# Exchanged PSUM banks and a new order of work around the SSD layer of a two-layer decoder trunk

## The chip, the cores and the metric

The kernel runs on one core of a Trainium2 chip. The metric is the time of one execution on the device in microseconds (us): the median of three runs. The core has five engines, each with an instruction stream of its own: PE (TensorE, matrix products), DVE (VectorE), ACT (ScalarE), POOL (GpSimd) and SP (SyncE, which here only issues DMAs). They wait for each other through semaphores. PE writes its products to PSUM, eight banks of 128 x 512 float32; DVE and ACT read them there.

## What is computed

Float32, 1024 tokens of width 1024, two residual layers, each followed by a SwiGLU network (FFN), and a last RMSNorm:

```python
def reference(x, ...):
    for layer in range(DEPTH):                # DEPTH = 2
        h = rmsnorm(x, mix_norm_w[layer])
        if layer % 2 == 0:
            x = x + attn_pool_mixer(h, ...)   # window attention beside trailing means
        else:
            x = x + ssd_mixer(h, ...)
        h = rmsnorm(x, ffn_norm_w[layer])
        x = x + swiglu(h, w_gate[layer], w_up[layer], w_down[layer])
    return rmsnorm(x, final_norm_w)

def ssd_mixer(u, w_in, ...):
    proj = u @ w_in                           # gate z | x, B, C | step sizes
    xbc = silu(causal_depthwise_conv(xbc, conv_w, conv_b))
    dt = softplus(dt_raw + dt_bias)
    A = -exp(A_log)
    y = ssd_chunked(xs, dt, A, Bm, Cm) + xs * D
    y = y * silu(z)                           # then RMSNorm over each of the 4 groups
    return y @ w_out

def swiglu(h, w_gate, w_up, w_down):
    return (silu(h @ w_gate) * (h @ w_up)) @ w_down
```

`ssd_chunked` works in 4 groups of heads and 8 chunks of 128 tokens: within a chunk a product masked by decays (exponentials of differences of running sums of dt*A), and a state that passes from chunk to chunk.

## The kernel before

Every operand of a float32 product is split into a high part (rounded, made by ACT, names in `_hi`) and the rest (`_lo`, made by POOL or DVE), and PE adds three products: hi x hi, lo x hi, hi x lo. Larger matrix products are written with seven products of half-size blocks, M1 to M7, in the manner of Strassen: POOL forms sums of weight blocks (`p_val`, `q_val`), ACT splits them (`p_hi`, `q_hi`), POOL takes the rest (`p_lo`, `q_lo`), PE multiplies (L2194 for the FFN and the projections), ACT copies some results out of PSUM (`copy_out` L1474, `q_copy` L1657) and DVE adds them up.

The stages follow each other: attention and pooling; FFN of layer 0, `ffn(0)`; the projection stage of the SSD layer, `q_stage`; four times `ssd_group`; FFN of layer 1.

In `ffn` the hidden columns go in 11 pairs, `p` = 0 to 10, products M1g to M7g for the gate and M1u to M7u for the up part. A product overwrites a bank only when the copy of what is in it has been made. Then the down product runs over 77 slices, `s` = 11 j + pair; for each one SP loads a block of hidden values and of weights, and ACT, POOL and DVE split them (`s_hi`, `s_lo`, `d_hi`, `d_lo`). In layer 0, SP also loads the columns of B and C (`bc_raw`, 512 KB each) and the first gate weights of the next stage (`wv_g`, 1 MB, through `load_q`) among these slices, and ACT and POOL split B and C (`bc_hi`, `bc_lo`, at the slices `BC_SLICES`).

`q_stage` first forms B and C of group 0 (`bc_sums` on PE) while the last token tiles are normalized, turned (`turn_T` on PE, `xn_hi` on ACT) and combined into the operands of the seven products (`turn_sums`, `turn_rests` on DVE, `turn_hi` on ACT, `turn_lo` and `turn_t4` on POOL). Then it runs 6 rounds of products, `p` = 0 to NQ-1 = 5, each with a half g and a half u, the last with g alone. Each half gives two rows, 128 channels of all tokens: ACT begins their convolution (`tap0`), DVE adds the other taps (`taps`, L3053), ACT applies SiLU (`row_silu`) and SP stores the row to memory (`store_row`). In the last round PE forms the step sizes (`dt_rows`, `folds`), DVE and ACT turn them into dt, exponentials and running sums (`step_sizes`, with `decay_sum_rows` on PE), and ACT stores the sums, from where each chunk loads them back as `mdec`, spread over the partitions.

`ssd_group` takes eight chunks. For chunk c, `token_major(c)` on PE turns B and x (L2520 to L2527), then come the state product (L2557, needs `xds` from POOL), `yoff` (L2564), and `ydiag` (L2572), which needs the mask `mdec` that ACT makes by exponentials (L1826, L1831) and DVE multiplies (L3325). Between these PE forms the gate z in 16 half products of 12 matmuls each, `z_half`, before the first chunk (`Z_BEFORE`) and behind each chunk (`Z_AFTER_CHUNK`); ACT applies SiLU to a finished pair behind chunks 1, 3 and 7.

The order is written out by hand for each engine; where the order of a kind of product differs between engines, lists such as `q_hi_order` count it.

```python
Z_BANKS = (6, 0, 1)
Z_BEFORE = {False: (0, 1, 2, 3), True: (2, 3, 4)}
Z_AFTER_CHUNK = {False: {0: (4,), 1: (5, 6), 2: (7,), 3: (8, 9), ...},
                 True: {0: (5,), 1: (6,), 2: (7,), 3: (8, 9), ...}}
SILU_AFTER_CHUNK = {1: (0, 1), 3: (2, 3), 7: (4, 5, 6)}
BC_SLICES = (17, 20)
```

## Time and profile before

| what | value |
|---|---|
| median of 3 runs | 2308.04 us (2307.09 to 2309.91) |
| the profiled execution | 2307.57 us, span 2305.8 us |
| PE busy | 2263.0 us, 98% of the span |
| DVE / ACT / POOL busy | 1303.4 / 1104.0 / 1319.5 us (57 / 48 / 57%) |
| PE's mean granted clock | 0.997 |
| DMA | 281.45 MB, mean 122 GB/s |

The page gives the sums by engine, groups of instructions and the chain of waits that ended last. The trace behind it can be asked for PE's waits by releaser, for instructions in order of time, and for the busy time of each engine in a stretch. Times in it count from the start of the span.

### The profile page before, as it was taken

What the parts mean: (1) busy time and instruction counts of PE and PEld (TensorE: products, weight loads), DVE (VectorE), ACT (ScalarE), POOL (GpSimd) and SP (SyncE); (2) the same over time, 40 slices, a digit from 0 to 9 for tenths busy, and PEclk for the clock granted to TensorE, in tenths of its full rate; (3) what the DMA queues carried; (4) which work ended last, traced back from release to release, by engine and by line L of the source; (5) the groups of instructions that cost most, each with busy time, mean ns of one, the idle gap of its engine ahead of it and who ended that gap; (6) DMA issues with size and microseconds to landing.
All of it is one profiled execution on the core that took longest, in us unless ns stands there. A gap on an engine that the chain in (4) does not pass through costs nothing.

```text
span 2305.8 us, 28957 instructions
## 1 busy us (share of the span) xinstructions
PE 2263.0 (98%) x10698; PEld 1848.2 (80%) x10698; DVE 1303.4 (57%) x1716; ACT 1104.0 (48%) x2016; POOL 1319.5 (57%) x950
## 2 busy tenths in 40 slices
PE   8999999999999999899999999999999999999998
PEld 6877878888888788778868888888878888888887
DVE  7356653333335887755558484848763333336677
ACT  4046543333333446555558373747643333333445
POOL 3234288777774654677724242424388777774654
PEclk9999999999999999999999999999999999999999
DMA  5100322323228854233245332323222323228754
GB/s 162 48 26 19 119 87 87 119 87 119 87 101 285 275 150 153 73 110 110 94 148 193 100 102 86 116 82 110 101 83 92 119 87 119 87 101 284 254 147 159
DMA packets 170807, 281.45 MB, mean 122 GB/s; under 512 B 19232, under 2 KB 104108, under 8 KB 168108
## 3 DMA queue, kind: packets, MB, share of 16 engines
q1 hardware_dynamic: 167084, 267.68, 34.5%
q10 hardware_dynamic: 3584, 11.93, 1.3%
q8 instruction: 86, 1.41, 0.3%
q14 instruction: 53, 0.43, 0.1%
HBM read 209.71 MB, written 69.86 MB: 121 GB/s over the span
## 4 chain that ended last, share of the span: by engine, by line
PE 87%; POOL 4%; DVE 4%; issue 2%; DMA 2%; ACT 1%; SPq 0%; POOLq 0%; ACTq 0%; DVEq 0%
PE ps L2194 40%; PE ps L1907 8%; PE ps L1909 8%; PE ps L1908 8%; PE ps L2284 5%; PE ps L2288 5%; PE ps L2280 5%; PE ps L2572 1%; PE ps L2564 1%; POOL p_lo L963 1%; PE ps L2557 1%; POOL p_val L989 1%; PE ps L1930 1%; POOL q_lo L1057 1%; POOL sq L1196 1%
## 5 line engine op out<-in xcount | busy, mean ns | idle before, releaser
L1042 POOL TENSOR_TENSOR s_lo<-s_val,s_hi 128x512 fp32r<-128x512 f32 x154 | 235.6, 1533 | 200.6 <-ACT s_hi L1559 200.4
L2842 DVE TENSOR_TENSOR xres<-ps,xres 128x512 f32<-128x512 f32 x132 | 90.5, 688 | 412.7 <-PE ps L2194 412.7
L938 POOL TENSOR_TENSOR w_lo<-w_raw,w_hi 128x1024 fp32r<-128x1024 f32 x50 | 119.5, 2392 | 267.4 <-ACT w_hi L1230 221.1
L963 POOL TENSOR_TENSOR p_lo<-p_val,p_hi 128x512 fp32r<-128x512 f32 x176 | 238.4, 1363 | 44.7 <-ACT p_hi L1371 33.7
L1371 ACT ACTIVATE p_hi<-p_val 128x512 fp32r<-128x512 f32 x176 | 111.0, 632 | 310.6 <-POOL p_val L989 310.6
L2194 PE MATMUL ps<-xn_hi,p_hi 128*128 128x512 f32 x704 | 189.8, 392 | 4.5 <-ACT xres L1474 4.5
L2194 PE MATMUL ps<-xn_lo,p_hi 128*128 128x512 f32 x704 | 188.9, 390 | 0.0
L2194 PE MATMUL ps<-xn_hi,p_lo 128*128 128x512 f32 x704 | 188.2, 389 | 0.0
L1559 ACT ACTIVATE s_hi<-s_val 128x512 fp32r<-128x512 f32 x154 | 97.0, 630 | 168.2 <-DMA d_val<-in_w_down 88.2
L1907 PE MATMUL ps<-xn_hi,w_hi 128*128 128x512 f32 x400 | 161.2, 403 | 4.2 <-DVE xres L3053 4.2
L2194 PEld LDWEIGHTS ps<-xn_hi,p_hi 128*128 128x128 f32 x704 | 132.0, 188 | 32.3 <-ACT p_hi L1371 5.3
L1908 PE MATMUL ps<-xn_lo,w_hi 128*128 128x512 f32 x400 | 156.7, 392 | 0.0
L1909 PE MATMUL ps<-xn_hi,w_lo 128*128 128x512 f32 x400 | 156.6, 391 | 0.0
L2194 PEld LDWEIGHTS ps<-xn_lo,p_hi 128*128 128x128 f32 x704 | 132.7, 189 | 27.8
L2194 PEld LDWEIGHTS ps<-xn_hi,p_lo 128*128 128x128 f32 x704 | 132.3, 188 | 27.6
L2280 PE MATMUL ps<-d_hi,s_hi 128*128 128x512 f32 x560 | 151.4, 390 | 1.1 <-DVE xres L2906 1.0
L2284 PE MATMUL ps<-d_lo,s_hi 128*128 128x512 f32 x560 | 150.9, 390 | 0.7 <-DVE d_lo L2894 0.7
L2288 PE MATMUL ps<-d_hi,s_lo 128*128 128x512 f32 x560 | 150.7, 389 | 0.0
L2894 DVE TENSOR_TENSOR d_lo<-rows_v,d_hi 128x512 fp32r<-128x512 f32 x108 | 116.6, 1081 | 25.1 <-ACT d_hi L1562 25.1
L1474 ACT ACTIVATE xres<-ps 128x512 f32<-128x512 f32 x132 | 77.9, 592 | 107.8 <-PE ps L2194 107.8
L1230 ACT ACTIVATE w_hi<-w_raw 128x1024 fp32r<-128x1024 f32 x48 | 50.0, 1051 | 159.9 <-PE ps L1909 154.7
L963 POOL TENSOR_TENSOR p_lo<-wv_g,p_hi 128x512 fp32r<-128x512 f32 x66 | 95.4, 1445 | 54.6 <-ACT p_hi L1371 54.6
(361 smaller groups left out, 5572.8 us busy)
## 6 DMA issues: line engine op xcount, KB each, us to landing
s_val<-hidden SPq DMA_DIRECT2D x154, 256.0 KB, 2.9
hidden<-xres SPq DMA_DIRECT2D x20, 1792.0 KB, 6.4
wv_g<-in_w_gate SPq DMA_DIRECT2D x22, 1024.0 KB, 5.1
wv_u<-in_w_up SPq DMA_DIRECT2D x20, 1024.0 KB, 5.1
d_val<-in_w_down SPq DMA_DIRECT2D x70, 256.0 KB, 4.2
rows_v<-in_w_down SPq DMA_DIRECT2D x64, 256.0 KB, 3.7
mdec<-decay_sums SPq DMA_DIRECT2D x32, 512.0 KB, 4.1
xres<-parked_x SPq DMA_DIRECT2D x24, 512.0 KB, 7.1
```

Of the source, the lines that this page charges most:

```text
L938: pool.tensor_tensor(w_lo[piece.slot][:, :], raw[piece.raw][:, :], f(w_hi[piece.slot][:, :]), ALU.subtract).then_inc(lo_done, 1)
L963: pool.tensor_tensor(p_lo[n][:, :, :], src, f(p_hi[n][:, :, :]), ALU.subtract).then_inc(p_lo_done, 1)
L1042: pool.tensor_tensor(s_lo[i][:, :], s_val[i][:, :], f(s_hi[i][:, :]), ALU.subtract)\
L1371: act.activation(p_hi[n][:, :, :], src, ACT.Copy).then_inc(p_hi_done, 1)
L1907: pe.matmul(dst, l_hi, r_hi, start=first, stop=False, skip_group_check=reopened)
L1908: pe.matmul(dst, l_hi, r_lo, start=False, stop=False, skip_group_check=reopened)
L1909: return pe.matmul(dst, l_lo, r_hi, start=False, stop=last, skip_group_check=reopened)
L2194: ins = pe.matmul(bank, l_[:, k, :], r_[:, k, :], start=first and k == 0, stop=last and k == H2 - 1, skip_group_check=reopened)
L2280: pe.matmul(banks[t_], s_hi[i][:, t_ * P:(t_ + 1) * P], d_hi[i][:, :], start=p == 0, stop=False)
L2284: pe.matmul(banks[t_], s_hi[i][:, t_ * P:(t_ + 1) * P], d_lo[i][:, :], start=False, stop=False)
L2288: pe.matmul(banks[t_], s_lo[i][:, t_ * P:(t_ + 1) * P], d_hi[i][:, :], start=False, stop=False)\
L2894: dve.tensor_tensor(d_lo[i][:, :], down_operand(DOWN[j], p, i), f(d_hi[i][:, :]), ALU.subtract).then_inc(d_lo_done, 1)
```

## The change

- **FFN:** `copy_out(1, "M5g")` and `copy_out(1, "M6g")` move ahead of the split of M7g of pair 1, in both layers.
- **Down stage of layer 0:** the loads of B and C go from slices 12 and 13 to 40 and 41, their splits from 17 and 20 to 46 and 49, and the load of `wv_g` from 26 to 62.
- **q_stage:** the banks of the two halves, of the rows, of `dt_rows`, `folds` and the running sums are exchanged. The first products of the stage wait for the add of tile 2 in place of tile 0. `turn_T(2)` and `turn_T(3)` come one place earlier on PE, the last tile's norm ahead of the first turn's sums on DVE. The first round's splits have a new order on ACT and on POOL. On SP a round's u load has the store of one row ahead of it in place of two. The loads of the first two pieces of group 0 are issued at the end of the stage.
- **Into group 0:** `decay_sum_rows` goes ahead of M4g; `token_major(0)` waits for `dts_v` 5 and stands ahead of `z_half` 2 to 4; the taps of the last two rows go behind the step sizes and behind `token_major(0)`; ACT splits piece 0 ahead of a copy, and POOL's second piece waits for the step sizes' end.
- **Groups 1 to 3:** two half products, 0 and 1, come ahead of the first chunk in place of 0 to 3; behind the chunks 0 to 4 come two each.

The core of the diff:

```diff
-        Z_BANKS = (6, 0, 1)
+        sums_tri, sums_T, sums_all = ps[:, 0, 0:BANK // 2], ps[:, 0, BANK // 2:], ps[:, 2, BANK // 2:]
+        def z_bank(g, n):
+            return ps[:, ((6, 0, 1) if g else (1, 0, 6))[n % 3], :]
-        Z_BEFORE = {False: (0, 1, 2, 3), True: (2, 3, 4)}
-        Z_AFTER_CHUNK = {False: {0: (4,), 1: (5, 6), 2: (7,), 3: (8, 9), 4: (10, 11), 5: (12,), 6: (13,), 7: (14, 15)},
+        Z_BEFORE = (0, 1)
+        Z_AFTER_CHUNK = {False: {0: (2, 3), 1: (4, 5), 2: (6, 7), 3: (8, 9), 4: (10, 11), 5: (12,), 6: (13,), 7: (14, 15)},
...
-            first = (2, 6)[i] if i < 2 else (2, 0, 6, 4)[(i - 2) % 4]
+            first = (6, 2)[i] if i < 2 else (6, 4, 2, 0)[(i - 2) % 4]
-            base = 4 * "gu".index(m)
+            base = 4 * "ug".index(m)
...
-        BC_SLICES = (17, 20)
+        BC_SLICES = (46, 49)
-                    if layer == 0 and s in (12, 13):
+                    if layer == 0 and s in (40, 41):
-                    if layer == 0 and s == 26:
+                    if layer == 0 and s == 62:
                         sp.wait_ge(bc_lo_done, 2)
                         load_q(0, "g")
...
                     load_q(p + 1, "g")
+                    if p:
+                        store_row(row_at(p - 1, "u", 1))
+                        store_row(row_at(p - 1, "u", 2))
                     store_row(row_at(p, "g", 1))
-                    store_row(row_at(p, "g", 2))
                     sp.wait_ge(q_lo_done, q_lo_order.count(0, p, "M4u"))
                     if p + 1 < NQ - 1:
                         load_q(p + 1, "u")
...
-                    store_row(row_at(p, "u", 1))
-                    store_row(row_at(p, "u", 2))
+                    store_row(row_at(p, "g", 2))
...
                 copy_out(1, "M1g")
+                copy_out(1, "M5g")
+                copy_out(1, "M6g")
                 p_hi_of(1, "M7g")
...
                     p_hi_of(p, "M2u")
-                    copy_out(p, "M5g")
-                    if p == 1:
-                        copy_out(p, "M6g")
+                    if p > 1:
+                        copy_out(p, "M5g")
...
                 bc_sums(0, 0, 1, range(4, NK))
+                turn_T(2)
                 bc_sums(0, 0, 2)
                 bc_sums(1, 0, 0)
-                turn_T(2)
+                turn_T(3)
                 bc_sums(1, 0, 1)
                 bc_sums(1, 0, 2)
-                turn_T(3)
...
+                last_norm()
                 turn_sums(0)
                 turn_rests(0)
-                last_norm()
...
                 if g == 0:
                     z_half(0)
+                    decay_sum_rows()
                     q_product(NQ - 1, "M4g")
                     z_half(1)
-                    decay_sum_rows()
+                    pe.wait_ge(dts_v, 5)
+                    token_major(0)
+                    z_half(2)
+                    z_half(3)
                     pe.wait_ge(taps_done, row_at(NQ - 1, "g", 1) + 1)
-                    token_major(0)
-                    pe.wait_ge(taps_done, row_at(NQ - 1, "g", 2) + 1)
-                    for i in Z_BEFORE[True]:
-                        z_half(i)
+                    z_half(4)
...
                     lo(piece(0))
-                    pool.wait_ge(q_full, q_order.count(0, NQ - 1, "M7g"))
+                    pool.wait_ge(dts_v, 5)
                 lo(piece(1))
```

How this moves instructions, at three places. ACT in pair 1 of layer 0's FFN: `p_hi7` belongs to M7g, L1474 (L1483 in the changed kernel) is `copy_out`. Before:

```order
L1371 ACTIVATE p_hi6_134<-p_val6_141 128x512 [waits sum_ready,product_full]
L1371 ACTIVATE p_hi3_135<-p_val3_142 128x512 [waits sum_ready,product_full]
L1474 ACTIVATE xres<-ps 128x512 [waits h_ready,product_full]
L1371 ACTIVATE p_hi7_136<-p_val7_143 128x512 [waits sum_ready,product_full]
L1371 ACTIVATE p_hi1_131<-wv_u_130 128x512 [waits wv_u_loaded,product_full]
L1371 ACTIVATE p_hi4_137<-wv_g_129 128x512 [waits wv_g_loaded,product_full]
L1371 ACTIVATE p_hi2_132<-wv_u_130 128x512 [waits wv_u_loaded,product_full]
L1474 ACTIVATE xres<-ps 128x512 [waits h_ready,product_full] x2
L1371 ACTIVATE p_hi5_133<-p_val5_140 128x512 [waits sum_ready,product_full]
```

The changed kernel:

```order
L1380 ACTIVATE p_hi6_134<-p_val6_141 128x512 [waits sum_ready,product_full]
L1380 ACTIVATE p_hi3_135<-p_val3_142 128x512 [waits sum_ready,product_full]
L1483 ACTIVATE xres<-ps 128x512 [waits h_ready,product_full] x3
L1380 ACTIVATE p_hi7_136<-p_val7_143 128x512 [waits sum_ready,product_full]
L1380 ACTIVATE p_hi1_131<-wv_u_130 128x512 [waits wv_u_loaded,product_full]
L1380 ACTIVATE p_hi4_137<-wv_g_129 128x512 [waits wv_g_loaded,product_full]
L1380 ACTIVATE p_hi2_132<-wv_u_130 128x512 [waits wv_u_loaded,product_full]
L1380 ACTIVATE p_hi5_133<-p_val5_140 128x512 [waits sum_ready,product_full]
```

The copies of M5g and M6g (x2) now stand with that of M1g (x3), ahead of M7g's split and the three splits of M1u, M4g and M2u.

POOL at the start of the q stage: `q_lo1` to `q_lo7` are the rests for M1 to M7, from `wv_g` for the half g and from `wv_u` for u; L1091 (L1100) are the T4 additions of `turn_t4`, L1098 (L1107) is `turn_lo3`. Before:

```order
L1057 TENSOR_TENSOR q_lo3_176<-q_val3_169,q_hi3_162 128x512
L1091 TENSOR_TENSOR t4_val_156<-t4_val_156,comb_val_153 128x4x128 x2
L1057 TENSOR_TENSOR q_lo1_172<-wv_g_129,q_hi1_158 128x512
L1091 TENSOR_TENSOR t4_val_156<-t4_val_156,comb_val_153 128x4x128 x2
L1057 TENSOR_TENSOR q_lo7_177<-q_val7_170,q_hi7_163 128x512
L1057 TENSOR_TENSOR q_lo2_173<-wv_g_129,q_hi2_159 128x512
L1098 TENSOR_TENSOR comb_lo_154<-comb_val_153,comb_hi_152 128x4x128
L1057 TENSOR_TENSOR q_lo1_172<-wv_u_130,q_hi1_158 128x512
L1057 TENSOR_TENSOR q_lo2_173<-wv_u_130,q_hi2_159 128x512
```

The changed kernel:

```order
L1066 TENSOR_TENSOR q_lo3_176<-q_val3_169,q_hi3_162 128x512
L1066 TENSOR_TENSOR q_lo1_172<-wv_g_129,q_hi1_158 128x512
L1066 TENSOR_TENSOR q_lo2_173<-wv_g_129,q_hi2_159 128x512
L1100 TENSOR_TENSOR t4_val_156<-t4_val_156,comb_val_153 128x4x128 x2
L1066 TENSOR_TENSOR q_lo1_172<-wv_u_130,q_hi1_158 128x512
L1100 TENSOR_TENSOR t4_val_156<-t4_val_156,comb_val_153 128x4x128 x2
L1066 TENSOR_TENSOR q_lo2_173<-wv_u_130,q_hi2_159 128x512
L1066 TENSOR_TENSOR q_lo7_177<-q_val7_170,q_hi7_163 128x512
L1107 TENSOR_TENSOR comb_lo_154<-comb_val_153,comb_hi_152 128x4x128
```

The rest of M1g passes the first pair of T4 additions, M2g's both pairs and M7g's, M1u's the second pair, M7g's and `turn_lo3`, M2u's the last two.

PE at the entry of group 0: L2428 and L2431 (L2440 and L2443) are `decay_sum_rows`, L2520 to L2527 `token_major(0)`, L1907 begins a gate half product, and L2206 is a product of the q stage, here M4g. Before:

```order
L2428 MATMUL ps<-gda_hi,tri 128x256 [waits dts_v]
L2428 MATMUL ps<-gda_lo,tri 128x256
L2428 MATMUL ps<-gda_hi,ones 128x256
L2428 MATMUL ps<-gda_lo,ones 128x256
L2431 MATMUL ps<-tri,gda_hi 128x128
L2431 MATMUL ps<-tri,gda_lo 128x128
...
L2520 MATMUL ps<-bc_rows 128x128 [waits rows_loaded0,taps_done]
L2522 MATMUL ps<-ident,bc_rows 128x128
L2527 MATMUL ps<-ident,yx 128x128 x4
L1907 MATMUL ps<-xn_hi,w_hi 128x512 [waits taps_done]
```

The changed kernel:

```order
L2440 MATMUL ps<-gda_hi,tri 128x256 [waits dts_v]
L2440 MATMUL ps<-gda_lo,tri 128x256
L2440 MATMUL ps<-gda_hi,ones 128x256
L2440 MATMUL ps<-gda_lo,ones 128x256
L2443 MATMUL ps<-tri,gda_hi 128x128
L2443 MATMUL ps<-tri,gda_lo 128x128
...
L2206 MATMUL ps<-t_hi,q_hi_164 128x512 [waits q_c_ready,q_hi_done]
L2206 MATMUL ps<-t_hi,q_hi_164 128x512 x3
L2206 MATMUL ps<-t_lo,q_hi_164 128x512 x4
L2206 MATMUL ps<-t_hi,q_lo_178 128x512 [waits q_lo_done]
```

The running sums stand behind the first gate half product and ahead of M4g, and `token_major(0)`, with a wait for `dts_v` in place of the taps, follows after M4g and the second half product.

## Rows read from the trace of the kernel before

**Rows 1.** Part 1 of the page: busy time, share of the span, instructions.

```profile
PE 2263.0 (98%) x10698; PEld 1848.2 (80%) x10698; DVE 1303.4 (57%) x1716; ACT 1104.0 (48%) x2016; POOL 1319.5 (57%) x950
```

**Rows 2.** PE's waits: engine, line, releaser: us in total, times, longest.

```profile
PE ps L2194 <- ACT xres L1474: 4.5, 2, 3.0
PE ps L1907 <- DVE xres L3053: 4.2, 1, 4.2
PE ps L2194 <- POOL q_lo L1057: 4.2, 3, 2.4
PE ps L2194 <- ACT q_tmp22g L1657: 2.8, 1, 2.8
PE ps L2352 <- ACT xn_hi L1666: 1.7, 1, 1.7
PE ps L2194 <- ACT q_tmp12g L1657: 1.5, 1, 1.5
PE ps L2520 <- DVE xres L3053: 1.5, 1, 1.5
PE ps L1907 <- POOL s_lo L1042: 1.2, 1, 1.2
PE ps L2280 <- DVE xres L2906: 1.0, 1, 1.0
PE ps L2284 <- DVE d_lo L2894: 0.7, 2, 0.5
```

**Rows 3.** Timeline of PE, layer 0's FFN: start, us, instruction, [idle before <- releaser].

```profile
333.57 2.04 PE L2194 MATMUL ps<-xn_hi,p_hi 128*128 128x512 f32 x4 [3.00 <-ACT xres L1474]
337.04 0.85 PE L2194 MATMUL ps<-xn_hi,p_lo 128*128 128x512 f32 x3
```

**Rows 4.** PE in a stretch without a stop: busy (x), PEclk, DMA share, GB/s.

```profile
400.00:600.00 200.00, 200.00 (x884) 1.00 0.29 102
```

**Rows 5.** Timeline of ACT in pair 1, layer 0.

```profile
330.76 0.63 ACT L1371 ACTIVATE p_hi<-p_val 128x512 fp32r<-128x512 f32 x1 [3.98 <-POOL p_val L989]
```

**Rows 6.** Layer 0's down stage, old and new place: busy, PEclk, DMA share.

```profile
742.00:764.00 22.00, 21.01 (x91) 16.46 (x89) 19.13 (x22) 12.80 (x21) 17.19 (x10) 1.00 0.98 359
842.00:856.00 14.00, 14.00 (x63) 11.63 (x62) 11.69 (x19) 7.60 (x13) 6.44 (x6) 1.00 0.56 164
```

**Rows 7.** Timeline of DVE and POOL in the old place.

```profile
758.10 0.68 DVE L2894 TENSOR_TENSOR d_lo<-rows_v,d_hi 128x512 fp32r<-128x512 f32 x1
759.89 2.85 POOL L1047 TENSOR_TENSOR bc_lo<-bc_raw,bc_hi 128x1024 fp32r<-128x1024 f32 x1
760.40 2.88 DVE L2894 TENSOR_TENSOR d_lo<-d_val,d_hi 128x512 fp32r<-128x512 f32 x1
```

**Rows 8.** Timeline of POOL at the q stage's start: T4 additions.

```profile
953.81 2.54 POOL L1091 TENSOR_TENSOR t_val<-t_val,comb_val 128x512 f32<-128x512 f32 x2
```

**Rows 9.** Timeline of SP's queue and ACT around round 1.

```profile
988.94 8.36 SPq L790 DMA_DIRECT2D conv_rows<-xres  x2
1003.30 0.63 ACT L1648 ACTIVATE q_hi<-wv_u 128x512 fp32r<-128x512 f32 x1 [3.06 <-DMA wv_u<-in_ssd_w_in]
```

**Rows 10.** Timeline of DVE, ACT and PE from the step sizes to chunk 2.

```profile
1179.29 2.55 DVE L3139 TENSOR_TENSOR dtmp<-dtmp,dtmp 128x256 f32<-128x256 f32 x1
1181.88 0.42 DVE L3140 SCALAR_TENSOR_TENSOR dtmp<-dtmp,dtmp 128x256 f32<-128x256 f32 x1
1195.51 2.45 ACT L1826 ACTIVATE mdec<-mdec,gconst 128x128 f32<-128x128 f32 x8 [5.21 <-DMA mdec<-decay_sums]
1215.92 1.29 DVE L3325 TENSOR_TENSOR mdec<-mdec,cbm 128x512 f32<-128x512 f32 x2 [0.50 <-ACT mdec L1831]
1217.82 1.09 PE L2572 MATMUL ps<-mdec,xdt 128*64 128x128 f32 x16
```

**Rows 11.** Timeline of POOL and PE in group 1, chunk 0.

```profile
1311.37 1.42 POOL L1180 TENSOR_TENSOR xds<-xdt,gconst 128x512 f32<-128x512 f32 x1 [0.73 <-DVE xdt L3305]
1319.37 1.02 PE L2557 MATMUL ps<-xds,btok 128*128 128x512 f32 x2
```

More of the change, by code:

```diff
@@ L820, in q_stage, with load_piece @@
                             .then_inc(wdt_loaded, 16)
-                    store_row(row_at(p, "u", 1))
-                    store_row(row_at(p, "u", 2))
+                    store_row(row_at(p, "g", 2))
+                sp.wait_ge(q_lo_done, q_lo_order.count(0, NQ - 1, "M4g"))
+                load_piece(0, 0)
+                load_piece(0, 1)
+                store_row(row_at(NQ - 2, "u", 1))
+                store_row(row_at(NQ - 2, "u", 2))
+            def load_piece(g, k):
+                piece = Piece(SSD0 + g * GP + k)
+                if k in Z_PIECES:
+                    load(piece, blocks[:, :, g * BG + zc + k, :])
+                else:
+                    load(piece, rows[:, g * BG + k - BG, :])
             ffn(0)
@@ L1696, in q_stage @@
                 table(ACT.Silu)
+                tap0(0)
                 q_hi_of(0, "M1g")
[L1698 removed]
+                q_hi_of(0, "M2g")
                 q_hi_of(0, "M7g")
[L1700 removed]
                 tap0(1)
[L1702 to L1703 removed]
+                turn_hi("T3", 0)
+                turn_hi("T3", 1)
                 q_copy(0, "M1g")
                 q_hi_of(0, "M1u")
+                turn_hi("T3", 2)
+                turn_hi("T3", 3)
                 row_silu(0)
@@ L2998, in ffn, with taps @@
                 q_stage(lambda: plain(NT - 1))
+            def taps(i):
+                g, k = ROWS[i]
+                full, row = flat(row_banks(i)), row_buffer(i)
+                dve.wait_ge(tap0_done, i + 1)
+                for shift in range(1, CONV):
+                    tap = GC_TAP + k * CONV + CONV - 1 - shift
+                    ins = dve.scalar_tensor_tensor(row[:, shift:], full[:, 0:S - shift], gconst[:, g, tap:tap + 1],
+                                                   row[:, shift:], ALU.mult, ALU.add)
+                    if shift < CONV - 1:
+                        step(ins)
+                    else:
+                        ins.then_inc(taps_done, 1)
             def q_stage(last_norm):
```

121 lines of the change are left out of this document (50 added, 71 removed).

## The prediction

> **What bounds the kernel now.** I read the page first: PE is busy 98% of the span [rows 1], so no other engine can set the time except where PE stands still. The second view is the list of PE's waits [rows 2]: it names every release that PE stood still for, with idle sum, count and longest. Beside the start of the program and the ends of three groups, which the change doesn't touch, it holds 23 us of idle time in five places. Third is PE's timeline at one of them [rows 3], because idle time is not the whole price. After 3.00 us of idle time in layer 0's FFN the next eight matmuls start from 333.57 to 337.04, 3.47 us, where a stretch with no stop runs 884 matmuls in 200 us [rows 4], 0.226 each, 1.81 for eight. So that stop cost 1.66 more, at nearly twice the regular spacing, the lower of the clock's two levels. A stop below 3 us costs, by the spacing of the starts around it, about 0.25 above its idle figure (an estimate).
>
> All sums are made against the profiled execution's own 2307.57 us; the median of the runs shown is 0.5 above it. A measurement of this kernel tells about 0.2%, 4.6 us, from no change.
>
> **A. copy_out for pair 1 goes ahead of M7g's split.** PE's M3g needs the bank that copy_out(1, M5g) empties. On ACT that copy stood behind M7g's split, before which ACT idled 3.98 for POOL's p_val [rows 5], and behind three more splits. Now the copies begin when M5g and M6g end (by PE's pace near 327.9 and 330.6), so M3g can start near 330.4. M7g's split then ends near 331.8 and PE wants it after M3g's twelve matmuls, 2.7 later: that wait is hidden. Both layers have it: idle 4.5 [rows 2], 1.66 for the slow matmuls, 0.25 twice, 6.6 in all. I take **6.5**. The bounds are 4.8 (only layer 0's) and 6.6.
>
> **B. In layer 0's down stage the B/C loads, their splits and the gate load move back** from slices 12, 13, 17, 20, 26 to 40, 41, 46, 49, 62. Stops of 1.2, 1.0 and 0.7 [rows 2] and a smaller one lie there, about 4.2 with restarts; layer 1, which has neither load nor split, has none. The old place is full: DMA share 0.98, POOL busy 17.2 of 22 us, DVE 19.1 of 22. The new one has a share of 0.56, POOL 6.4 of 14, DVE 11.7 of 14 [rows 6]. So 2 MB more of loads fit, and POOL's 2.85 for a split fits. DVE is the narrow one: the d_lo beside a split took 2.88 in place of 0.68 [rows 7], 2.2 more, where 2.3 of 14 us are free. I take **4.0**, bounds 0 and 4.4. The Trainium skill (SBUF — State Buffer, "Who interferes with whom") says that a VectorE operation with both inputs in SBUF and a GpSimd operation that reads SBUF exclude each other for a whole instruction; rows 7 agree with it. By that rule alone the move saves less, since d_lo and the splits meet in the new place as in the old: 2.9 in place of 4.0, and 2282 in all, an estimate that rival 2 works out.
>
> **C. The q stage's start.** Stops for xn_hi (1.7), POOL's q_lo (4.2 in three) and a small first one: with restarts about 7.0. turn_T(2) and (3) come one place earlier and the last norm tile is finished ahead of a turn's sums, which gives the turns about 2 us. On POOL the q_lo of M1g passes a pair of T4 additions, 2.54 [rows 8]; M2g's passes two pairs and M7g's, 6.4; M1u's passes a pair, M7g's and T3, 5.1 or more. Those cover stops of 1.4, 2.4 and 0.4 even when PE arrives earlier by the stops before them; the narrowest margin I work out is 0.5 to 0.9. The first wait of the stage is now for tile 2's add, about 0.4 later, inside the wait for turn_T(0). I take **6.7**, bounds 4 and 7.1.
>
> **D. Round 1.** ACT idled 3.06 ahead of M1u's split for the load wv_u [rows 9], which SP had queued behind the store of row (0, g, 2). That row's SiLU comes late. With one store ahead, the load goes out some 8 us earlier (the two stores held the queue from 988.94 for 8.36 [rows 9]), and PE's wait for q_tmp22g (2.8) with its restart goes: **3.0**. The second, q_tmp12g (1.5), stays: its copy stands in ACT behind a SiLU that waits for DVE's taps. Bounds 2 and 4.8. The stores that move later free row buffers that ACT's tap0 needs again only a round later: nothing.
>
> **E. Into the first SSD group.** Two waits for taps, 1.5 and 4.2, with restarts, and nine matmuls at the lower level after the second (1.9, as in A): 8.1. Sums now go ahead of M4g, token_major(0) and z2 to z4 fill what the taps need; the step sizes no longer share time with POOL's splits, beside which two operations were stretched, one to 2.55 where its neighbour takes 0.42 [rows 10], 2.1 more. A new stop of about 0.8 for the sums is left on PE, so token_major(1) comes 7.3 earlier. But it is the decay load that starts ACT's chain of exponentials (ACT idled 5.21 for it), and it comes only about 6 earlier: about 4 from the two operations, the rest from sums that no longer stand behind M4g and taps (an estimate). ACT is then busy without a gap into chunk 2, whose mask DVE got at 1215.92 after waiting 0.50 for ACT; it ended at 1217.21 and PE used it at 1217.82 [rows 10]: a margin of 0.6. So PE keeps about 6 + 0.6 and I take **6.3**, bounds 4 and 7.6. Late next there is ACT. Two waits are new: token_major(0) on PE for the sums' last copies, which end while PE is in M4g, and POOL's split of piece 1 for the same; behind it stands only xds of chunk 0, and PE needs the piece at z4, some 7 us after the split's 2.4.
>
> **F. Groups 1 to 3, the part that the title names: 0.** PE has no stop inside these groups, so nothing is to be won. What is lost is cover: 24 matmuls, 5.4 us, between the first and second chunk's transposes. xds of chunk 0 ends at 1312.79 and PE uses it at 1319.37 [rows 11]; it will want it at 1313.9, a margin of 1.1. The masks are done near the same time. From chunk 1 on one half product less stands ahead, from chunk 3 on none. ACT's second SiLU waits 2.7 longer, and its next exponentials still end some 3 us ahead of PE. Bounds: 0 gain, and the loss of rival 3.
>
> **Sum:** 6.5 + 4.0 + 6.7 + 3.0 + 6.3 + 0 = 26.5, and 2307.57 − 26.5 = **2281 us**.
>
> **The rivals.**
> 1. *The gain of C to E is given back, because ACT and POOL set the pace there.* For: ACT runs without a gap into chunk 2, and the margins in C are below 1 us. Against: it needs several at once. C at 4 and E at 4 cost 5.0 more: 2286.
> 2. *The stops of the down stage come again in the new place.* If a split holds d_lo for its whole length and a load delays what the next slice needs, B is 0: 2285. For: the 2.2 against 2.3 of rows 7 and 6; a DVE operation held for a split's whole 2.85 [rows 7] is 0.5 beyond what is free, 1.1 for two. Against: the DMA share there, and one split, not two, in 14 us.
> 3. *The end is slower: in groups 1 to 3 PE waits for ACT's and DVE's mask path at each of the first chunks.* The cover taken away is 5.4 ahead of chunk 0 and 2.7 ahead of each of chunks 1 and 2, 10.9 a group; a stop this long restarts at the lower level (1.66). If the path needed all of it anew at each chunk, three groups would lose 3 × 12.5 = 37.6: 2318. It decides from 10.4 a group, where 31.1 outweighs the 26.5 and the 4.6 of the measurement. Against: the inputs of chunk 0 are there 1.1 before PE's new time.
> 4. *The order's waits are not where I put them, and only A and D bring anything*: 2307.57 − 9.5 = 2298. Against: rows 2 name the releasers.
>
> **How the numbers follow.** Forecast 0.68, rival 1 0.14, rival 2 0.10, rival 3 0.03, rival 4 0.05. Low end: A to E at their best, 6.6 + 4.4 + 7.1 + 4.8 + 7.6 = 30.5, 2277, and 1 us for the spread of runs. High end: rivals 1 and 2 together, 9.0 above 2281, with the spread: 2291. That leaves out rivals 3 and 4 and some mixtures. Faster by over 0.2% is below 2303: forecast and rivals 1, 2 and 4, less a little for mixtures with rival 3, 0.95. Rival 3 gives 0.02 slower and, where it only eats the gain, 0.03 within 0.2%.
>
> **What would show it.** PE's waits should have lost both lines on ACT xres L1474, those on s_lo, on the down stage's d_lo and xres, on xn_hi and q_lo, and q_tmp22g; q_tmp12g's 1.5 should stand, with a stop below 1 us at the sums and perhaps one at group 0's chunk 2. The groups' three waits for sq should stand, with no new wait on mdec or xds in groups 1 to 3. Wrong would be any new stop of over 3 us on PE, or waits for d_lo near slices 46 to 64.

## The result and the profile after

The changed kernel takes 2293.8 us (median of 4 runs, 2291.7 to 2295.36), the kernel before 2307.57 beside it (4 runs, 2305.35 to 2309.91): a ratio of 0.994, interval 0.9922 to 0.9957, 0.6% faster. The direction was forecast, the size was not: 13.8 us gained where 26.5 were worked out, and 2293.8 lies outside the range of 2276 to 2291. The profiled execution took 2291.7 us with a span of 2290.0, 15.8 less than the span before; it is the shortest of the four runs, so the trace shows 2 us more gain than the median.

The page of the changed kernel, part 1, answers to [rows 1]:

```profile
span 2290.0 us, 28960 instructions
PE 2260.5 (99%) x10698; PEld 1844.9 (81%) x10698; DVE 1330.2 (58%) x1716; ACT 1102.0 (48%) x2016; POOL 1319.2 (58%) x950
```

DVE is busy 26.8 us longer with the same 1716 instructions: some of them have become slower, and that matters below. PE's waits of the changed kernel, for [rows 2] (released by, total us, times, longest; left out are two waits at the start of the program, which stand before too, and two of 0.2):

```profile
PE ps L2206 <- ACT xres L1483: 4.1, 4, 1.3
PE ps L2600 <- POOL sq L1205: 1.6, 3, 0.5
PE ps L2569 <- POOL xds L1189: 1.4, 1, 1.4
PE ps L2206 <- ACT q_tmp12g L1667: 1.4, 1, 1.4
PE ps L2586 <- DVE mdec L3337: 1.3, 1, 1.3
PE ps L2296 <- DVE d_lo L2908: 1.0, 2, 0.7
PE ps L2440 <- DVE gda_lo L3159: 0.5, 1, 0.5
```

The waits for xn_hi, q_lo, q_tmp22g, s_lo, the add of the down stage (DVE xres L2906) and the taps (DVE xres L3053) are gone, as forecast; q_tmp12g and sq stand, and a stop of 0.5 for the sums (gda_lo) came, as forecast. A stop for the mask of group 0's chunk 2 (mdec) was called possible. Three lines were not forecast: the copies of the FFN (ACT xres, L1474 before and L1483 now) still cost 4.1 in four stops where 4.5 stood in two, d_lo cost 0.7 before and costs 1.0 now, and xds is new. The waits for d_lo stand at slices 49 and 63, and "waits for d_lo near slices 46 to 64" was one of the prediction's own signs of being wrong.

PE runs the same 10698 matmuls in both kernels, so the start of the same matmul, by its number, can be subtracted. Where that difference changes, time is won or lost, with the restarts that no list of waits names. Read at every 200th matmul:

| part | forecast | won | lost again | left |
|---|---|---|---|---|
| A, copies, layer 0 | 4.8 | 4.8 | 2.9 | 1.9 |
| A, copies, layer 1 | 1.7 | 1.7 | 2.9 | -1.2 |
| B, down stage of layer 0 | 4.0 | 4.0 | 2.8 | 1.2 |
| C, start of the q stage | 6.7 | 6.6 | 0 | 6.6 |
| D, round 1 | 3.0 | 3.2 | 0 | 3.2 |
| E, into group 0 | 6.3 | 7.4 | 3.2 | 4.2 |
| F, groups 1 to 3 | 0 | 0 | 0 | 0 |

The left column adds up to 15.9, the span's difference is 15.8. So the stops that the change takes away were priced rightly in A to D; in E 7.4 were won, close to the 7.3 that the prediction named for the entry, of which it expected to lose 1.0 again. What is missing, 10.7 of 26.5, are new stops in A (5.8), B (2.8) and E (2.1 beyond what was expected).

**A: where the new stops come from.** ACT in the changed kernel, from the copies to the second stop (start, us, line, out<-in, idle before and releaser):

```profile
330.70 0.60 ACT L1483 ACTIVATE xres<-ps 128x512 f32<-128x512 f32 x1 [2.12 <-PE ps L2206]
331.19 0.62 ACT L1380 ACTIVATE p_hi<-p_val 128x512 fp32r<-128x512 f32 x1
...
345.98 0.63 ACT L1380 ACTIVATE p_hi<-p_val 128x512 fp32r<-128x512 f32 x1 [3.11 <-POOL p_val L998]
346.51 0.61 ACT L1495 ACTIVATE xres<-xres 128x512 f32<-128x512 f32 x1
347.03 0.58 ACT L1483 ACTIVATE xres<-ps 128x512 f32<-128x512 f32 x1
```

POOL at the same place, the 14.2 us behind it (length; PE, weight loads, DVE, ACT, POOL with their counts; clock; DMA share; GB/s), and PE's two stops in layer 0:

```profile
327.32 1.74 POOL L998 TENSOR_TENSOR p_val<-wv_g 128x512 f32<-128x512 f32 x1
331.89 1.30 POOL L972 TENSOR_TENSOR p_lo<-p_val,p_hi 128x512 fp32r<-128x512 f32 x1 [2.84 <-ACT p_hi L1380]
```

```profile
331.80:346.00 14.20, 14.20 (x64) 11.74 (x64) 1.38 (x2) 4.02 (x9) 13.84 (x11) 1.00 0.59 202
```

```profile
347.75 1.16 PE L2206 MATMUL ps<-comb_hi,p_hi 128*128 128x512 f32 x4 [0.77 <-ACT xres L1483]
355.05 1.17 PE L2206 MATMUL ps<-comb_hi,p_hi 128*128 128x512 f32 x4 [1.27 <-ACT xres L1483]
```

POOL's sum for M7g was ready at 329.06. ACT could not split it until 331.19, since the copy of M6g now stands ahead and waits for PE's M6g. POOL idled 2.84 for that split. After it POOL has one operation after another, ACT's split of M7u waits 3.11 for POOL at 345.98, and behind that split stands the copy of M1u (347.03) that PE needs. The second stop is the copy of M6u, 7 us on. In the kernel before, POOL began the same operation, M7g's rest, only 0.4 earlier:

```profile
331.46 1.27 POOL L963 TENSOR_TENSOR p_lo<-p_val,p_hi 128x512 fp32r<-128x512 f32 x1 [0.80 <-ACT p_hi L1371]
```

There PE's own stop of 3 us kept it behind POOL. Now PE comes 4.8 earlier and POOL does not.

**B: the new place is full.** Busy time by stretch (length; PE, weight loads, DVE, ACT, POOL with their counts; clock; DMA share; GB/s):

```profile
826.00:840.00 14.00, 13.31 (x59) 10.70 (x58) 14.00 (x13) 5.04 (x8) 11.49 (x7) 1.00 0.32 94
840.00:854.00 14.00, 13.85 (x58) 10.28 (x57) 14.00 (x20) 7.63 (x13) 6.29 (x5) 1.00 0.50 152
```

DVE is busy 14.00 of 14.00 us, twice, where the kernel before had 11.7 at about the same slices [rows 6]. Its operations beside POOL's splits, POOL, and PE's largest stop:

```profile
824.44 2.89 DVE L2908 TENSOR_TENSOR d_lo<-rows_v,d_hi 128x512 fp32r<-128x512 f32 x1
827.25 1.77 DVE L2898 TENSOR_TENSOR rows_v<-rows_v 128x512 f32<-128x512 f32 x1
828.95 1.79 DVE L2908 TENSOR_TENSOR d_lo<-rows_v,d_hi 128x512 fp32r<-128x512 f32 x1
832.36 0.68 DVE L2908 TENSOR_TENSOR d_lo<-rows_v,d_hi 128x512 fp32r<-128x512 f32 x1
834.76 2.33 DVE L2898 TENSOR_TENSOR rows_v<-rows_v 128x512 f32<-128x512 f32 x1
838.71 1.87 DVE L2920 TENSOR_TENSOR xres<-ps,xres 128x512 f32<-128x512 f32 x3
841.71 1.87 DVE L2920 TENSOR_TENSOR xres<-ps,xres 128x512 f32<-128x512 f32 x3
```

```profile
823.90 2.88 POOL L1056 TENSOR_TENSOR bc_lo<-bc_raw,bc_hi 128x1024 fp32r<-128x1024 f32 x1 [0.54 <-ACT bc_hi L1585]
826.74 5.14 POOL L1051 TENSOR_TENSOR s_lo<-s_val,s_hi 128x512 fp32r<-128x512 f32 x3
834.13 2.40 POOL L1056 TENSOR_TENSOR bc_lo<-bc_raw,bc_hi 128x1024 fp32r<-128x1024 f32 x1 [2.25 <-ACT bc_hi L1585]
838.85 1.21 PE L2296 MATMUL ps<-d_lo,s_hi 128*128 128x512 f32 x4 [0.69 <-DVE d_lo L2908]
```

The same d_lo takes 0.68 alone, 1.79 beside POOL's s_lo, and 2.89 beside bc_lo. Both splits fall into 12.6 us, from 823.90 to 836.53. The loss in B is 2.2 at slices 49 to 52 and 0.6 at slice 63, beside the gate load.

**E: the decay load.** ACT stores the sums, SP waits for them and issues the decay load. SP's queue, and ACT's exponentials that wait for it:

```profile
1165.65 0.47 SPq L804 DMA_DIRECT2D yx<-conv_rows  x1
1174.91 0.94 SPq L856 DMA_DIRECT2D mdec<-decay_sums  x2
```

```profile
1169.03 0.38 ACTq L1797 DMA_DIRECT2D decay_sums<-sumT  x1
1178.87 2.45 ACT L1838 ACTIVATE mdec<-mdec,gconst 128x128 f32<-128x128 f32 x8 [6.29 <-DMA mdec<-decay_sums]
```

From the store to the load are 5.9 us. Before, it was 3.7:

```profile
1187.86 0.38 ACTq L1786 DMA_DIRECT2D decay_sums<-sumT  x1
1191.54 0.81 SPq L838 DMA_DIRECT2D mdec<-decay_sums  x2
```

Beside the store SP's row loads now fill the DMA engines, whose share (last but one figure) is 1.04; in the kernel before it was 0.14 from 1188 to 1192.

```profile
1168.00:1172.00 4.00, 4.00 (x22) 3.39 (x21) 3.36 (x6) 2.55 (x4) 1.81 (x1) 1.00 1.04 397
```

### The profile page after: what moved, and what is told of

It reads as the page before. It is cut to its first block, busy times and chain, and to the rows that moved or that the text cites. A ratio compares the mean times of both kernels' runs of the same rounds, so it can differ in the third digit from the quotient of the medians.

```text
span 2290.0 us, 28960 instructions
## 1 busy us (share of the span) xinstructions
PE 2260.5 (99%) x10698; PEld 1844.9 (81%) x10698; DVE 1330.2 (58%) x1716; ACT 1102.0 (48%) x2016; POOL 1319.2 (58%) x950
## 4 chain that ended last, share of the span: by engine, by line
PE 90%; DVE 3%; POOL 2%; ACT 2%; DMA 1%; issue 1%; SPq 0%; ACTq 0%; DVEq 0%; POOLq 0%
PE ps L2206 43%; PE ps L1919 8%; PE ps L1921 8%; PE ps L1920 8%; PE ps L2296 5%; PE ps L2300 5%; PE ps L2292 5%; PE ps L2586 1%; PE ps L1942 1%; PE ps L2576 1%; PE ps L2364 1%; PE ps L2569 1%; DVE d_lo L2908 1%; POOL sq L1205 1%; PE ps L2129 1%
## 5 line engine op out<-in xcount | busy, mean ns | idle before, releaser
L2206 PE MATMUL ps<-xn_hi,p_hi 128*128 128x512 f32 x704 | 188.9, 390 | 0.1
L2206 PE MATMUL ps<-xn_lo,p_hi 128*128 128x512 f32 x704 | 188.2, 389 | 0.0
L2206 PE MATMUL ps<-xn_hi,p_lo 128*128 128x512 f32 x704 | 188.2, 389 | 0.0
L2206 PEld LDWEIGHTS ps<-xn_lo,p_hi 128*128 128x128 f32 x704 | 132.1, 188 | 27.5
L2206 PEld LDWEIGHTS ps<-xn_hi,p_lo 128*128 128x128 f32 x704 | 132.1, 188 | 27.5
L2206 PEld LDWEIGHTS ps<-xn_hi,p_hi 128*128 128x128 f32 x704 | 131.5, 188 | 27.8 <-issue 0.9
L2908 DVE TENSOR_TENSOR d_lo<-rows_v,d_hi 128x512 fp32r<-128x512 f32 x108 | 129.7, 1204 | 20.0 <-ACT d_hi L1572 19.9
L1483 ACT ACTIVATE xres<-ps 128x512 f32<-128x512 f32 x132 | 78.1, 592 | 112.9 <-PE ps L2206 112.9
```

What stands on the lines that cost most here:

```text
L2206: ins = pe.matmul(bank, l_[:, k, :], r_[:, k, :], start=first and k == 0, stop=last and k == H2 - 1, skip_group_check=reopened)
L2908: dve.tensor_tensor(d_lo[i][:, :], down_operand(DOWN[j], p, i), f(d_hi[i][:, :]), ALU.subtract).then_inc(d_lo_done, 1)
```

## The experiments

Eleven kernels ran, all built on the changed kernel. "After" is the changed kernel's own trace (span 2290.0). Spans of one kernel's runs differ by up to 4.3 us, so what a kernel gains or loses at one place is read by matmul numbers; a span alone tells little below that. No kernel takes C or D back: their share rests on the two traces.

**a_undo.** In both layers:

```diff
-                copy_out(1, "M5g")
-                copy_out(1, "M6g")
                 p_hi_of(1, "M7g")
...
-                    if p > 1:
-                        copy_out(p, "M5g")
+                    copy_out(p, "M5g")
+                    if p == 1:
+                        copy_out(p, "M6g")
```

> Undoes part A alone: copy_out(1, M5g) and (1, M6g) go back behind M7g's split, all else as in the changed kernel. Theory 1 (the early copies only move the stop: ACT now waits for PE's M6g before it can split M7g, POOL's chain behind that split runs without a gap and makes PE stop later, at two copies, in each layer): PE's wait for xres of 3.0 in layer 0 and of 1.5 in layer 1 comes back, both later stops of 0.8 and 1.3 near 348 and 355 go, and the same two near 1717 and 1725 go; the span is within 1.5 us of the changed kernel's. Theory 2 (part A is worth its 6.5 and what was lost was lost elsewhere): the later stops stay and the span is 6 to 7 us longer than the changed kernel's, about 2296.5.

2293.63 us (ratio to before 0.9945, 0.993 to 0.996), span 2291.8. The four stops at the copies are replaced by two:

```profile
PE ps L2205 <- ACT xres L1483: 6.0, 2, 3.0
```

Layer 0 loses 4.9 and gets 2.9 back, layer 1 loses 3.2 and gets 2.9 back: part A is worth 2.3 on top of the rest of the change, by the span 1.8, not 6.5. The span misses theory 1's bound of 1.5 by 0.3. Layer 1's stop is 3.0 here and 1.5 in the kernel before; why it differs between the two is open. That the new stops belong to part A is shown.

**a_split.** The copy of M6g alone goes back, right behind M7g's split:

```diff
                 copy_out(1, "M5g")
-                copy_out(1, "M6g")
                 p_hi_of(1, "M7g")
+                copy_out(1, "M6g")
```

> Copies M5g ahead of M7g's split and M6g behind it. Theory 1 (it was the wait for PE's M6g on ACT that starved POOL for 2.84 us): POOL's p_lo of M7g starts about 2 us earlier, the stops at the copies near 348 and 355 shrink below 0.5 each or go, in both layers, and PE ends each FFN 1.5 to 2.9 us earlier than in the changed kernel, 3 to 5.8 us in all. Rival (POOL is simply full in this stretch, whenever ACT hands it the split): the two stops stay at about 0.8 and 1.3, no more than 0.5 us gained a layer. Second rival: PE waits for the copy of M6g at M3g instead, idle 1 or more near 331, and the gain goes there.

2291.49 us (0.994, 0.9925 to 0.9955), span 2289.3. POOL's p_lo of M7g starts 2.26 earlier:

```profile
329.63 1.30 POOL L972 TENSOR_TENSOR p_lo<-p_val,p_hi 128x512 fp32r<-128x512 f32 x1 [0.80 <-ACT p_hi L1380]
```

The first stop is gone in both layers, which gains 1.27 and 1.24; the second stands. ACT ahead of it, and PE:

```profile
352.31 0.63 ACT L1380 ACTIVATE p_hi<-p_val 128x512 fp32r<-128x512 f32 x1 [3.13 <-POOL p_val L998]
352.85 0.58 ACT L1483 ACTIVATE xres<-ps 128x512 f32<-128x512 f32 x1
```

```profile
353.57 1.16 PE L2206 MATMUL ps<-comb_hi,p_hi 128*128 128x512 f32 x4 [1.24 <-ACT xres L1483]
```

So the theory explains 2.5 of the 5.8, less than the 3 that it expected at least. The copy of M6u at 352.85 stands behind a split that waits 3.13 for POOL, while PE had ended M6u 3.4 earlier. The first rival is right about the second stop, where POOL is late all the same, but not about the first, and more than its 0.5 a layer came; the second fails, since PE has no idle time at M3g.

**a_split2.** With a_split, and for pair 1 that copy passes the split:

```diff
                     copy_out(p, "M5u")
+                    if p == 1:
+                        copy_out(p, "M6u")
                     if not last:
                         p_hi_of(p + 1, "M5g")
-                    copy_out(p, "M6u")
+                    if p > 1:
+                        copy_out(p, "M6u")
```

> The copies of M5g and M6g as in a_split, and for pair 1 the copy of M6u also passes the split of the next pair's M5g on ACT. Theory (the stop of 1.24 near 353.6 that a_split left is a copy queued behind a split that waits 3.13 for POOL, while PE's M6u ended about 3 us earlier): that stop and its twin near 1723.9 go, PE passes them without idle time, and the span is 2.6 to 3 us shorter than a_split's, about 5.4 shorter than the changed kernel's, which is what the prediction missed in part A. Rival (POOL's late sums delay PE anyway): a PE wait for p_hi or p_lo of M1g to M5g of pair 2 of about 1 us follows in the stop's place, and the gain stays below 1.

2287.9 us (0.9916, 0.9896 to 0.9936), span 2287.5. By matmul numbers layer 0 is 2.8 and layer 1 1.8 faster than after, 4.6 in all: the stop near 355 is gone in both layers, and in layer 1 the one for M1u's copy is back with 0.48 idle. Most of part A's missing 5.8 is thus shown to be these queued copies. The span won only 2.5 of 4.6: group 0 gave 2.3 back (see e_rows2).

**b_undo.** Part B alone is taken back:

```diff
-        BC_SLICES = (46, 49)
+        BC_SLICES = (17, 20)
...
-                    if layer == 0 and s in (40, 41):
+                    if layer == 0 and s in (12, 13):
...
-                    if layer == 0 and s == 62:
+                    if layer == 0 and s == 26:
```

> Undoes part B alone: the B and C loads go back to down slices 12 and 13, their splits to 17 and 20, the gate load to 26. Theory 1 (in the new place DVE has no free time, so nearly what is gained at 743 to 784 is lost at 839 to 879): the four stops of about 3 us idle at slices 17 to 27 come back, those of the changed kernel near 839 to 850 and 879 go, and the span is 0.5 to 2 us longer than the changed kernel's. Theory 2 (B as predicted is worth 4.0 and the stops near 839 have another cause than loads and splits): the stops near 839 stay and the span is about 4 us longer.

2293.21 us (0.9945, 0.993 to 0.996), span 2290.0, the same as after. PE loses 3.0 by slice 30 and has 2.8 of it back by slice 64: the stops for s_lo (1.25 idle) and for the add of xres (1.01) return, those near 839 to 850 and 879 go. Two of the four old stops came back, not four. Both theories put a price on part B, 0.5 to 2 and 4; measured this way it is worth 0.2. That is less than what varies: from matmul 3200 to 4100, which holds the down stage's stops, b_undo takes 204.7 us, the kernel before 205.7, and the seven kernels with part B as in the change (after, a_undo, a_split, a_split2, e_rows, e_rows2, f_undo) 203.8 to 206.4. So the 1.2 of the table is one trace's, and part B as it stands is not told from nothing. What it does at the new place is plain: from matmul 3700 to 4000 the seven take 70.4 to 72.3, the kernel before and b_undo 68.0.

**b_late.** Only the splits and the gate load move, to slices 67, 69 and 72; the loads stay:

```diff
-        BC_SLICES = (46, 49)
+        BC_SLICES = (67, 69)
...
-                    if layer == 0 and s == 62:
+                    if layer == 0 and s == 72:
```

> The B and C loads stay at slices 40 and 41; their splits go to slices 67 and 69 and the gate load to 72, where d_lo is ready 4 to 6 us ahead of PE. Theory 1 (DVE's d_lo was held by the splits in a place where adds already filled it): the four stops at slices 49 to 52 (1.2 idle and more with restarts) and the one at 63 go, no new one follows, PE ends the down stage about 2.8 us earlier than in the changed kernel. Theory 2 (the two loads at 40 and 41 are what delays the ring, and the splits only meet it): the stops at 49 to 52 stay at above half their size. Rival 3 (the work moved to the last part delays the norm tiles and the q stage): the stops go, and one of 1 us or more comes at the first transposes or at q_lo after 915.

2290.25 us (0.9926, 0.9906 to 0.9946), span 2289.6. No stop above 0.1 is left at the slices, and behind slice 64 PE has won 2.8 on after; from matmul 3200 to 4100 it takes 202.1, less than any of the seven. The loads at 40 and 41 are therefore not the cause; the splits and the gate load are. At slices 46 to 56 DVE now has room:

```profile
826.00:840.00 14.00, 14.00 (x63) 11.59 (x62) 13.04 (x21) 6.25 (x11) 7.43 (x5) 1.00 0.34 95
840.00:854.00 14.00, 14.00 (x63) 11.62 (x62) 8.74 (x15) 8.10 (x14) 8.10 (x5) 1.00 0.60 189
```

13.04 and 8.74 in place of 14.00 twice. Rival 3 showed in small: a stop of 0.24 idle for xs_n at 896.62; by the q stage 0.5 is lost. Group 0 then gave back 1.9, as in a_split2.

**b_dve.** The splits stay at slices 46 and 49, but DVE computes the rest:

```diff
-                    if layer == 0 and s in BC_SLICES:
-                        k = BC_SLICES.index(s)
-                        pool.wait_ge(bc_hi_done, k + 1)
-                        pool.tensor_tensor(bc_lo[k][:, :, :], bc_raw[k][:, :, :], f(bc_hi[k][:, :, :]), ALU.subtract)\
-                            .then_inc(bc_lo_done, 1)
...
                     slice_lo(j, p)
+                    if layer == 0 and s - 1 in BC_SLICES:
+                        k = BC_SLICES.index(s - 1)
+                        dve.wait_ge(bc_hi_done, k + 1)
+                        dve.tensor_tensor(bc_lo[k][:, :, :], bc_raw[k][:, :, :], f(bc_hi[k][:, :, :]), ALU.subtract)\
+                            .then_inc(bc_lo_done, 1)
```

> The B and C splits stay at slices 46 and 49, but their second halves (bc_lo) are computed on DVE, one slice later, in place of POOL. Theory 1 (DVE is held by the splits that run on POOL: d_lo and d12 took 2.9 and 2.3 beside bc_lo, where alone they take 0.68): DVE pays about 1.3 for each bc_lo itself and no operation there is longer than 1.8, and the stops at slices 49 to 52 shrink to less than half of the changed kernel's 1.2 idle. Theory 2 (DVE has no free time at this place whoever does the split, because the three adds for each slice and the 1.8 beside s_lo fill it): the stops stay within 0.4 of their size, or grow.

2292.18 us (0.993, 0.9906 to 0.9954), span 2291.1. DVE does more work at the same place, and the stops at slices 49 to 52 vanish, all of them; PE gains 2.2 there. Beside the gate load two stops stand, at slices 62 and 63 (0.47 and 0.34 idle), where after has one (0.27). DVE's own bc_lo, beside s_lo and alone:

```profile
826.53 2.31 DVE L2983 TENSOR_TENSOR bc_lo<-bc_raw,bc_hi 128x1024 fp32r<-128x1024 f32 x1
837.18 1.21 DVE L2983 TENSOR_TENSOR bc_lo<-bc_raw,bc_hi 128x1024 fp32r<-128x1024 f32 x1
```

So theory 2 falls: it is POOL's splits that took DVE's time. In after they held DVE's operations up by 2.2 and 1.65 (2.89 and 2.33, less 0.68); the same work costs DVE 1.21 alone. The expectation that nothing would be longer than 1.8 was missed by the first of these rows. The span rose because group 0 gave back 2.1 and a decay load of group 2 came late (1.2 idle at 1474, 1.5 by matmul numbers).

**e_rows.** SP issues the second half of the rows behind the decay loads:

```diff
                     load_rows(0, 0)
-                    load_rows(0, 1)
...
                     load_decay(0)
                     load_decay(1)
+                    load_rows(0, 1)
                     load_piece(g, 2)
```

> The load of the second half of B, C and x rows for group 0 is queued behind the two decay loads in place of ahead of the store of the sums. Theory 1 (the row loads fill the DMA engines just when the step-size sums are stored, so that SP issues the decay load 5.9 us after the store in place of 3.7): the decay load is issued 1.5 to 2.5 us earlier, about 1173, lands about 2 us earlier, PE's stops for xds (1.4) and for chunk 2's mask (1.3) shrink by as much together, and the span is 1.5 to 2.5 us shorter. Rival 1 (the store's own completion takes 5.9 us whatever runs beside it): no change of the decay load's issue, and the same stops. Rival 2 (the late second half of the rows delays the transposes and B, C splits of chunks 4 to 7): a new PE wait for these rows after 1200 that takes the gain back.

2294.12 us (0.9949, 0.9932 to 0.9965), span 2291.8. The store was issued at 1169.81, and the decay load 2.3 us later, not 5.9:

```profile
1172.12 1.83 SPq L856 DMA_DIRECT2D mdec<-decay_sums  x2
```

That half of theory 1 holds and rival 1 falls. The gain did not come: the stop for xds grew to 2.40. ACT's row shows why:

```profile
1184.26 1.06 ACT L1239 ACTIVATE w_hi<-w_raw 128x1024 fp32r<-128x1024 f32 x1 [4.22 <-DMA w_raw<-in_ssd_w_in]
```

Piece 2, which SP here issues behind the rows, is late instead, and ACT's exponentials of chunk 1 stand behind its split.

**e_rows2.** The rows also go behind piece 2:

```diff
                     load_decay(1)
                     load_piece(g, 2)
+                    load_rows(0, 1)
```

> The second half of the row loads goes behind the load of piece 2 as well. In e_rows the decay load landed 2.5 us earlier, but ACT then idled 4.22 at 1184.26 for piece 2, which SP had queued behind those rows and whose transfer shared the engines with them. Theory (the price of E is this one chain on ACT: decay load, exponentials, split of piece 2, exponentials of chunks 1 and 2): ACT's idle time ahead of piece 2's split falls below 1.5, and PE's stops for xds and for chunk 2's mask fall from 1.40 and 1.34 to below 0.5 together, 2 us or more shorter. Rival (piece 2 cannot land before about 1183 because the first half of the rows and the masks' own load fill the engines): ACT idles 3 or more there again and the span does not change by more than 0.7.

2289.6 us (0.9923, 0.9903 to 0.9943), span 2288.9. The same row of ACT, and what is left of PE's two stops:

```profile
1180.79 1.06 ACT L1239 ACTIVATE w_hi<-w_raw 128x1024 fp32r<-128x1024 f32 x1 [1.23 <-DMA w_raw<-in_ssd_w_in]
```

```profile
PE ps L2586 <- DVE mdec L3337: 0.8, 1, 0.8
```

The stop for xds is gone, PE is 2.2 earlier through group 0: E's missing 2.1. The stop for the mask misses the bound of 0.5 for both together by 0.3. The gains given back go with the same transfer. From the store to the decay load are 5.9 to 6.2 us in after, a_undo, b_undo and f_undo, 7.5 to 7.7 in a_split, a_split2, b_late and b_dve, and 2.3 in the kernels whose second half of the rows goes behind. The four are those in which PE reaches group 0 by 1.3 to 3.0 earlier than in after; why the store took 1.6 longer there with the same order is open. So is why it took 3.7 in the kernel before, beside few transfers, and 2.3 here beside half of the rows.

**f_undo.** Part F alone:

```diff
-        Z_BEFORE = (0, 1)
-        Z_AFTER_CHUNK = {False: {0: (2, 3), 1: (4, 5), 2: (6, 7), 3: (8, 9), ...
+        Z_BEFORE = (0, 1, 2, 3)
+        Z_AFTER_CHUNK = {False: {0: (4,), 1: (5, 6), 2: (7,), 3: (8, 9), ...
```

> Undoes part F alone: four gate half products ahead of the first chunk in groups 1 to 3, and the old numbers behind chunks 0 to 2, the banks staying as in the change. Theory (the prediction: PE has no stop inside these groups either way): PE's time from the first chunk of group 1 to the end of group 3 changes by less than 0.3 us, no wait for mdec or xds in groups 1 to 3, the waits for sq stay at 0.52 to 0.53. Rival (the earlier chunks buy time for the end of the group, or the thinner cover costs restarts that the list of waits does not name): 1 us or more over the three groups, in either direction.

2295.18 us (0.9949, 0.9932 to 0.9965), span 2292.6. PE stands 2.16 behind after when it leaves group 0, 2.16 in each of the groups behind the moved half products, and 2.18 when it leaves group 3: no difference. The 2.16 itself arose before, in the down stage (1.9) and in group 0 (0.7), less 0.5 at the start, places that the edit doesn't touch: two traces differ there by that much without a cause in the code.

**best1 and best2.** best1 is a_split2, b_late and e_rows2 together, and in round 1 of the q stage

```diff
+                    if p == 1:
+                        q_copy(p, "M6g")
                     q_hi_of(p, "M5u")
                     row_silu(row_at(p - 1, "u", 2))
-                    q_copy(p, "M6g")
+                    if p > 1:
+                        q_copy(p, "M6g")
```

> a_split2, e_rows2 and b_late together, and in round 1 of the q stage the copy of M6g passes the split of M5u and a SiLU on ACT (its stop of 1.39 near 999.3). Theory (the four losses are independent and in series on PE): against the changed kernel's own trace 4.6 for the copies, 2.3 for the splits, 2.2 for the rows and 1.5 for round 1, 10.6 in all, a span near 2279.5 and a time near 2281.5, 0.5 per cent faster than the change and 1.1 per cent faster than before. Rival (group 0's decay chain gives back what comes before it, as in a_split2 and b_late, where stops for xds grew from 1.40 to 2.5): the span stays above 2283.

2280.99 us (0.9882, 0.9863 to 0.9902), span 2279.5: expected were 2281.5 and 2279.5. By matmul numbers PE is 10.45 earlier than after when it leaves layer 1's copies, and stays so; q_tmp12g's wait is gone, 1.6. The rival falls: with the rows behind, nothing is given back in group 0. One late decay load in group 2 cost 1.6 here (1.2 idle), as in b_dve; in the other traces that stop is absent, and why it comes is open.

best2 adds two moves: the copy of M1u of pair 1 passes the split of M7u, and piece 2 is loaded between the decay loads.

```diff
                     p_hi_of(p, "M3u")
+                    if p == 1:
+                        copy_out(p, "M1u")
                     p_hi_of(p, "M7u")
...
                     load_decay(0)
-                    load_decay(1)
                     load_piece(g, 2)
+                    load_decay(1)
```

> best1 with two more moves: for pair 1 the copy of M1u passes the split of M7u and a SiLU on ACT (for the stop of 0.48 that a_split2 kept near 1716 in layer 1), and SP issues piece 2's load between the two decay loads. Theory: the stop near 1716 goes, 0.6, and the one for chunk 2's mask (0.75 in e_rows2) falls by about 0.4; 1 us shorter than best1. Rival: both are below what else varies from run to run, no difference of more than 0.5.

2279.44 us (0.9874, 0.9859 to 0.989), span 2277.9: 1.2% faster than before, and the runs (2278.98 to 2279.69) lie below all of the changed kernel's. PE has no wait for xds or mdec in its list, and of the copies this is left:

```profile
PE ps L2215 <- ACT xres L1483: 0.2, 1, 0.2
```

Against best1 it wins 1.6 in the span, as much as the decay load of group 2 cost, which best1 happened to get late. By matmul numbers the mask's stop in group 0 gives 0.8 and layer 1's copies 0.3, near the 1 expected, but layer 1's down stage took 0.8 more, as it did by 0.7 in b_late without an edit there. So the two moves do what was expected at their places and are, in the time, below what varies.

## Why the prediction was wrong in A, B and E, and where it held

**C, D and F held.** 6.6 for 6.7, 3.2 for 3.0 with q_tmp12g left over as said, and 0 for 0 with the cause confirmed by f_undo.

**A failed at the sentence "that wait is hidden".** The times that the step worked out came true: the copies began at 327.98 and 330.70, M3g started at 330.50, M7g's split ended at 331.81, and PE did not stop for it. The two stops that go were worth 6.5. But the step asked only when PE wants M7g's split. It did not follow what else waits for it: ACT's wait ahead of the split moved from POOL (3.98 idle in [rows 5]) to PE's M6g (2.12), POOL idled 2.84, and with 13.84 of the next 14.2 us busy it could not follow a PE that comes 4.8 earlier. The copies of M1u and M6u stand in ACT behind splits that wait for POOL, and there PE pays 2.9 in each layer, 5.8 where the sum had nothing. a_split2 gave 4.6 of it back. No rival had this, and the bounds of A, 4.8 to 6.6, left no room for it: 0.7 was left. With A's 6.5 and the other parts as measured the time would have been 2285.9, inside the range.

**B failed at "2.2 more, where 2.3 of 14 us are free" and at "one split, not two, in 14 us".** Slices 46 and 49 lie three slices apart, some 8 us of PE's time, and the two splits ran within 12.6 us. They held DVE's operations up by 2.2 and 1.65, 3.9 where 2.3 are free. And the surplus is not a stock: behind the first split POOL runs three s_lo in a row, and each of DVE's operations that meets one takes 1.1 more, until DVE is busy 14.00 of 14. With its adds a slice then takes DVE 3.0 (the adds at 838.71 and 841.71) and PE 2.7, so the lead does not come back there. Rival 2 described the held operations and priced them at 4.0 given back; 2.8 came in this trace, 2.2 of it here. Its other half, a load that delays the next slice, is not borne out by b_late. The gate load at slice 62 was not priced; the stop beside it, 0.6, goes in b_late and not in b_dve. The Trainium skill (SBUF — State Buffer, "Who interferes with whom") says that a VectorE operation with two inputs in SBUF contends with a GpSimd operation that reads SBUF, that the lock is exclusive, and that the order of issue decides which of them waits. The rows agree: d_lo, started 0.54 behind bc_lo, ended 0.55 behind it, and in b_dve DVE's bc_lo took 2.31 when it started 0.5 behind an s_lo. The estimate that was made from the rule, 2.9 in place of 4.0, was nearer to the 1.2 that was left, though still too high.

**E was right in mechanism, and one term was mis-sized.** Of the decay load it said that "it comes only about 6 earlier". The store of the sums does: 1187.9 before, less the 12.9 won until then, is 1175.0, and now it is at 1169.0. But the load landed only 3.8 earlier (ACT's exponentials at 1178.87; before at 1195.5 [rows 10], less 12.9, 1182.6), since the store now falls beside SP's row loads. PE keeps 4.2, these 3.8 and 0.4 of the margin, where 6 and 0.6 were added and 6.3 taken. e_rows and e_rows2 show that order to be the cause. The Trainium skill (DMA: Bandwidth & Descriptors, "Issuing engines are not separate DMA queues") says that transfers issued by different engines interleave on the same 16 DMA engines; 2.3 against 5.9 for the same small store on ACT's queue, with half and with all of the rows on SP's, agrees; the 3.7 of the kernel before, beside few transfers, is not explained by it.

best1, in which these three are mended, took 2280.99 where 2281 was forecast. That they agree so closely is chance: best1 also loses q_tmp12g's 1.6, which the forecast let stand, and pays 1.6 for the late load in group 2.
